# Four modulation tiles of each recurrent pair moved behind the branch output

### What is the reference?

```python
mod = cond @ w_ada[layer] + b_ada[layer]            # cond = silu(c): one row, 6 * 2048 columns
shift1, scale1, gate1, shift2, scale2, gate2 = split(mod, 6)
h = x * (1.0 + scale1) + shift1
...
# hybrid_mixer: stick-breaking attention beside a gated linear recurrence (HGRN2)
fgate = lb + (1.0 - lb) * sigmoid(hg_f)
o = hgrn2_chunk_scan(hg_q, 1.0 - fgate, log(fgate), hg_i)
o = o * rsqrt(mean(square(o), axis=-1) + RMS_EPS)
b_out = merge_heads(o) * hg_norm_g * silu(hg_g)
merged = sigmoid(gate_a) * (a_out @ w_branch_a) + sigmoid(gate_b) * (b_out @ w_branch_b)
y = merged @ w_out
x = layer_norm(ALPHA * x + (1.0 + gate1) * y)
h = x * (1.0 + scale2) + shift2
# then the PEER channel mixer: gathered experts, a second residual and layer norm
```

### What was edited?

All four modulation tiles of a pair are taken behind the pair's branch output (`s_bt`), in place of two ahead of the decay factors and two ahead of the scaling of the output. TensorE's wait for all branch outputs moves from ahead of the gate loop to the projection that reads them, and ScalarE, which writes work memory shared with the recurrent stage, gets that wait ahead of its gate loop.

```diff
@@ scalar engine, ahead of the gate loop
+            act_e.wait_ge(s_bt, 1 + PAIRS)
             with me.loop(GATES, 0) as i:
                 act_e.wait_ge(used[0], i + (1 + F_GATE[0] + 1))
                 act_e.wait_ge(s_am, 1 + i)
@@ tensor engine, gate loop
-            pe.wait_ge(s_bt, 1 + PAIRS)
             with pe.Fori(0, GATES) as i:
                 pe.wait_ge(loaded[0], i * 16 + (F_GATE[0] + 1) * 16)
                 pe.wait_ge(s_ea, 1 + i)
...
                 project_t(2, 2, attn_t, BRANCH_KT).then_inc(s_a, 1)
                 pe.wait_ge(s_bm, 1 + i)
+                pe.wait_ge(s_bt, 1 + PAIRS)
                 project_t(3, 2, hgrn_t, BRANCH_KT, BRANCH_KT).then_inc(used[2], 1)
@@ vector engine, one pair of the recurrent stage
                 last.then_inc(s_d, 1)
-                for r in range(2):
-                    ada_tile(r, sums, i * 4 + r, i * 2)
                 dve.wait_ge(s_x2, i * 2 + 2)
                 dve.wait_ge(s_hq, i + 1)
...
                     v.tensor_reduce(score_t[:, m], masked.rearrange("p l t -> p t l"), AX_X, ALU.add).then_inc(s_sc, 1)
-                for r in range(2):
-                    ada_tile(r, sums, i * 4 + (r + 2), i * 2 + 1)
                 dve.wait_ge(s_rs, i + 1)
...
                                 g_t.rearrange("p (h t) -> p h t", h=2), ALU.mult).then_inc(s_bt, 1)
+                for r in range(2):
+                    ada_tile(r, sums, i * 4 + r, i * 2)
+                for r in range(2):
+                    ada_tile(r, sums, i * 4 + (r + 2), i * 2 + 1)
```

### What does the profiler show before the change?

One profiled execution on the slowest core, in us unless ns is written; L12 is line 12 of the kernel. 1 busy time (PEld: TensorE's weight loads), 2 busy tenths in 40 slices (PEclk: granted clock), 3 DMA queues, 4 the chain that ended last, 5 costly groups with the idle time before them and its releaser, 6 DMA issues.

```text
span 2251.7 us, 27834 instructions
## 1 busy us (share of the span) xinstructions
PE 1922.9 (85%) x10667; PEld 1309.0 (58%) x10667; DVE 1353.5 (60%) x2003; ACT 385.2 (17%) x1010; POOL 801.0 (36%) x556
## 2 busy tenths in 40 slices
PE   4899899998999999999788878978875777787775
PEld 4788688887888888888555545555551111222111
DVE  7831278787444451137798889767775544555457
ACT  0122122121000000012232311634440000000001
POOL 1000000000000000003565445776786865666663
PEclk9999999999999999999899999989985898999997
DMA  9973365656557556318999999999999999999997
GB/s 386 424 293 113 149 261 205 280 226 258 224 230 292 224 224 261 141 73 301 343 370 417 410 416 411 407 412 395 393 399 381 392 416 413 398 405 415 400 394 285
DMA packets 104463, 722.47 MB, mean 321 GB/s; under 512 B 29950, under 2 KB 29982, under 8 KB 32046
## 3 DMA queue, kind: packets, MB, share of 16 engines
q0 software_dynamic: 78832, 465.61, 52.0%
q1 hardware_dynamic: 25522, 255.45, 28.5%
HBM read 858.38 MB, written 4.21 MB: 383 GB/s over the span
## 4 chain that ended last, share of the span: by engine, by line
PE 41%; DMA 33%; DVE 14%; issue 7%; POOL 3%; ACT 2%; SPq 0%; DVEq 0%; POOLq 0%
PE ps L858 21%; DMA arena<-expert_u,expert 13%; DMA arena<-expert_v,expert_q 12%; PE ps L866 10%; DMA mod_rows<-expert_v,expert_q 3%; DMA mod_rows<-expert_u,expert 3%; PE ps L882 3%; PE ps L1101 2%; POOL arena L535 2%; DVE work L1541 2%; DMA arena<-ada_early 2%; DVE buf_a L1541 2%; DVE mod_rows L1293 1%; PE ps L1135 1%; DVE work L1349 1%
## 5 line engine op out<-in xcount | busy, mean ns | idle before, releaser
L1541 DVE CUSTOM_DVE_ANT_0 work<-arena,buf_b 128x2048 f32<-128x2048 f32 x166 | 380.8, 2294 | 259.1 <-DMA arena<-expert_u,expert 258.3
L858 PE MATMUL ps<-buf_a,arena 128*128 128x256 f32 x1920 | 423.0, 382 | 6.1 <-DVE arena L1367 5.3
L1101 PE MATMUL ps<-arena,mod_rows 128*32 128x512 f32 x1648 | 248.1, 682 | 188.5 <-DMA arena<-expert_v,expert_q 157.4
L858 PEld LDWEIGHTS ps<-buf_a,arena 128*128 128x128 f32 x1920 | 366.9, 192 | 56.8 <-issue 6.7
L535 POOL DMA_INDIRECT arena<-expert_v,expert_q x206 | 333.7, 1620 | 159.5 <-PE ps L1101 87.7
L535 POOL DMA_INDIRECT arena<-expert_u,expert x205 | 286.9, 1400 | 182.0 <-DVE work L1541 77.2
L523 POOL DMA_DIRECT2D arena<-ada_late x32 | 16.9, 529 | 774.2 <-DVE mod_rows L1293 642.3
L1123 PE MATMUL ps<-arena 128*128 128x256 f32 x1024 | 263.4, 407 | 5.3 <-DMA arena<-dense_u 5.3
L1123 PEld LDWEIGHTS ps<-arena 128*128 128x128 f32 x1024 | 197.1, 201 | 121.0 <-issue 89.7
L1101 PEld LDWEIGHTS ps<-arena,mod_rows 128*32 128x32 f32 x1648 | 38.1, 114 | 301.5 <-DMA arena<-expert_v,expert_q 228.9
L698 ACT ACTIVATE work<-work 32x4 f32<-32x4 f32 (+3 forms) x320 | 66.4, 207 | 556.7 <-DVE work L1541 549.4
(11 more groups left out here) (256 smaller groups left out, 2092.4 us busy)
## 6 DMA issues: line engine op xcount, KB each, us to landing
arena<-weights SPq DMA_DIRECT2D x62, 2048.0 KB, 8.1
arena<-ada_late POOLq DMA_DIRECT2D x32, 2048.0 KB, 9.7
arena<-ada_early SPq DMA_DIRECT2D x16, 2048.0 KB, 17.9
arena<-dense_u SPq DMA_DIRECT2D x32, 1024.0 KB, 9.0
arena<-expert_v SPq DMA_DIRECT2D x32, 1024.0 KB, 9.2
arena<-w_early SPq DMA_DIRECT2D x8, 1536.0 KB, 9.9
arena<-expert_v,expert_q POOLq DMA_INDIRECT x206, 18.3
arena<-expert_u,expert POOLq DMA_INDIRECT x205, 18.2
```

Of the source, the lines that this page charges most:

```text
L858: last = mm(ps[:, bank, c * TOKENS:(c + 1) * TOKENS], ring[slot][:, first + k, c * P:(c + 1) * P], rhs[:, k, :], start=(k == 0), stop=(k = ...
L1101: last = mm(ps[j * GROUP:(j + 1) * GROUP, n // HEADS * QUADS + g, :], spread_w[n % 2][:, e, :], slot[:, j * QCOLS:(j + 1) * QCOLS], start= ...
L1541: v.tensor_tensor_reduce(out=products[n], in0=u_slot[s], in1=h2[:, n // HEADS], scale=1.0, scalar=0.0, op0=ALU.mult, op1=ALU.add, accum_ou ...
```

### How long did it take before?

| | before |
|---|---|
| time, median of 3 runs | 2248.87 us (2248.66 to 2249.47) |
| span of the profiled execution | 2251.7 us |
| PE (TensorE matmul) busy | 1922.9 us, 85% |
| DVE (VectorE) busy | 1353.5 us, 60% |
| ACT (ScalarE) busy | 385.2 us, 17% |
| POOL (GpSimd) busy | 801.0 us, 36% |
| chain that ended last, by engine | PE 41%, DMA 33%, DVE 14%, issue 7% |
| modulation tiles (L1293), 32 of 128x4096 | 143.4 us, 4482 ns each |
| loads of those tiles (L523), 2048 KB each | 32, median 9.7 us to landing |

### Faster or slower?

The edit cost 1.0% of the run time.

The kernel with the change took 2275.64 us (median of five runs, 2270.12 to 2275.89) against 2249.47 us before (2248.66 to 2255.15). The ratio is 1.0100, 95% interval 1.0089 to 1.0111: slower by about 1%, some 20 to 25 us. The forecast was 2259 us, so the direction was right and the size less than half of what came.

The account below looks back on a forecast made before the run. The prediction took TensorE to set the pace of the recurrent stage, with VectorE nearly level. New waits of 25 us less 15 us of vanished waits made 10 us slower, 2259 us, range 2251 to 2268 us.

Parts of the forecast that it names:

- What goes away: Recurrent stage: TensorE's four waits ahead of the transposes, 9.8 us, and 5.3 us at the first gate projection vanish, together 15.1.
- What comes: Recurrent stage: four tiles in a row through two slots bring the factors 9 us later, costing TensorE 25 us.
- the new wait: TensorE before the cross products of pairs two, three and four: 8.3 us each after 0.8 us to spare, 25 us.
- the row of four tiles: VectorE behind the output: two loaded tiles take 9.0 us, the third ends at 19.4, the fourth at 23.8 us.
- The slack of the gate work: VectorE between output and next gates: gate work began 11.4 us after the output, and would begin 12.4 us later.
- The output was taken to fall 0.7 us later: Pair's output against TensorE: falls later, adding 0.7 us to the delay of the next pair's gate work.
- the chain got 5.2 us back: Chain to the decay factors: without its two tiles and with the query copy out of the way, 4 us back.
- The way to the other side: Recurrent stage: reloads cost VectorE nothing, chain only some 2.5 us late per pair, about 2242 us; chance of faster 0.06.
- The range: Whole kernel: 2251 to 2268 us; fastest landing, 7.5 us, gives 4 us slower, slowest, 13.3, about 21.

### Why was the prediction right in direction and wrong in size?

**The main cause.** The change makes VectorE take four modulation tiles in a row between one pair's branch output and the next pair's gate work, through two slots. In the kernel after, the four take 27.1 us (327.1 to 354.2) for 18 us of work, because the third and fourth wait 4.85 and 4.17 us for loads that can be asked for only when a slot has been read. The gate work behind them has 9.7 to 11.4 us of slack, so the decay factors come late, and TensorE stands still 13.1 us ahead of the cross products of pairs two, three and four: 39.4 us in all, where the waits that the change removes come to 15.1. With the same four passes and no load between them, TensorE waited 4.1 us a pair and the kernel took 2246.5 us in place of 2275.6. So about 9 us of each wait are the loads, and some 4 us the plain work. With only two tiles behind the output, already loaded, and two left ahead of the factors, there was no such wait, and the kernel took 2230.9 us, 0.8% under the one before.

**What goes away: right.** The forecast said that the 9.8 us ahead of the transposes and the 5.3 us at the first gate projection would vanish. Both did. Moving the wait for the branch outputs, and no tile, made the recurrent stage 5.2 us shorter and the kernel 2244.4 us, so the second of the two is real and nothing later takes it back. With two of the tiles left ahead of the factors, where both waits are away and no new one has come, the recurrent stage was 19.3 us shorter than before, more than 15.1.

**What comes: the right mechanism, a term too small.** The forecast put the new wait at 8.3 us a pair, three times, after taking off 0.8 us that the factors had to spare because TensorE waited that long at the same place for a copy by ScalarE. That short wait now lies inside the long one, so the 13.1 us measured are 12.4 net. Three times the missing 4.1 us are 12 of the 16 us by which the loss of the recurrent stage was missed (309.4 us in place of 283.2, so 26.2, against a forecast of 10). The step that failed is above all the length of the row of four tiles, and smaller terms beside it:

- The row was put at 23.8 us and took 27.1: 3.3 us too little. The load of the fourth tile was taken at 9.7 us, the median landing of all tile loads in the kernel before. It landed 12.6 us after it was asked for, and ran at 12.8; the load of the third landed in 8.8. This was not new. In the kernel before, the loads asked for at 324.4, 394.5 and 464.9 us, some 4.6 us behind the other slot's load and with a weight chunk under way, had landed in 12.8, 12.7 and 12.7 us, and the ones ahead of them in 8.7 to 8.8; the median hid this. The fourth load was asked for at 337.0 us, while a weight chunk asked for at 335.3 and the rest of the third tile's load were under way. The Trainium skill, "DMA: Bandwidth & Descriptors", section "Issuing engines are not separate DMA queues", says that transfers asked for by different engines run on the same 16 DMA engines and interleave. The trace agrees with it: the weight chunk asked for at 321.0 us, with no tile load beside it, landed in 7.9 us, and the one asked for at 335.3, between two tile loads, in 13.1. No run here moved the weights alone, but in the kernel before two loads asked for 4.7 us behind the other slot's, where no chunk was under way yet (at 363.8 and 434.1 us), took 10.8 and 11.4 us.
- The slack of the gate work was read from one pair, 11.4 us. Over the three pairs that matter VectorE's waits for the gate's exponential in the kernel before were 32.3 us, 10.8 each: 0.6 us.
- The output was taken to fall 0.7 us later against TensorE; measured from the start of the next projections it was 1.1 us on average: 0.4 us.
- The projections that run beside the chain were taken at the length they had before, 42.6, 43.2 and 41.5 us. They took 41.4 each at a granted clock of 1.00, where the first two had 0.98 and 0.96 before, behind TensorE's waits ahead of the transposes. A faster TensorE comes to the factors sooner and waits longer for them: 1.0 us on average.

Against these, the chain got 5.2 us back from the tiles that no longer stand in it (26.4 us before, 21.2 after, from the reciprocal to the last factor), and not 4. The sum, 3.3 + 0.6 + 0.4 + 1.0 - 1.2 = 4.1 us a pair, is what was missing.

**The clock: not in the forecast.** Behind each of the three long waits the products ran at half clock for a few microseconds. The kernel after, the first 5 us of the products of the third pair:

```profile
456.10:461.00 4.90, 4.87 (x23) 4.87 (x24) 0.19 (x1) 0.38 (x1) 0.00 (x0) 0.50 0.00 0
```

0.50 is the lower of the engine's two levels, 1.2 GHz of 2.4. The stretches from the cross products to the next pair's projections took 25.7, 26.3 and 25.4 us where the first pair's, which had no long wait ahead of it, took 23.7: 6.3 us in all. The Trainium skill, "TensorE: Matmul & The Clock Gate", Part 1, says that the gated clock is the default and that activity releases it. The trace agrees: TensorE had done nothing for 13 us, and the clock was back at 1.00 in the next stretch (380.5 to 401.8 us, for the second pair). On the other side the three later projections became 3.1 us shorter, and the transposes, which had run slower behind their waits, 1.3 us. The first projections of the stage ran 2.1 us longer, at a clock of 0.93, for which no cause in the change was found; three other kernels of this case had it too. The sum of these, some 4 us, is the rest of the 16 us that were missed. The clock does not ask for so long a wait: in the kernel with the same four passes and no loads between them, TensorE waited only 4.1 us, and the stretches behind took 25.3, 25.2 and 25.9 us at 0.93, 0.93 and 0.90, which is 5.3 us in all over 23.7.

**The way to the other side.** The forecast's rival was that reloads cost VectorE nothing, 2242 us. The kernel without loads between the tiles took 2246.5 us, with waits of 4.1 us a pair (3.4 net of the copy's) where that sum had 2.5, and with the clock's cost on top. So the rival's arithmetic was near and its condition false, and the forecast was right to give it little: no load in the trace landed fast enough. The range, 2251 to 2268 us, was drawn from the fastest and the slowest landing with all else as before, so it had no room for less slack, a faster TensorE or the clock, and it was too narrow.

**Not the exponentials.** The tiles ahead of the factors also covered ScalarE's exponentials. With nothing there, two tiles ahead of the scaling and two behind the output, the factors were in time and the kernel took 2242.7 us. So uncovering them makes no factor late by itself. Where the chain is late already, they do count: in the kernel with the change VectorE waits 3.8 us a pair for them, and that is why taking 9 us of tiles out of the chain gave only 5.2 back.

**What stays open.** How much of the fourth load's 12.6 us is the weight chunk beside it, and how much the third tile's load ahead of it, was not tried; the 10.8 and 11.4 us of the two loads without a chunk at their start suggest that both count.

### What carries over to other kernels?

A stream through two slots has two tiles ready, and each further one in the same row waits for what is left of its load, here 4 to 5 us each. Count the tiles that fit in a gap by the slots that are full when the gap opens, not by the engine's idle time: here two fitted into 11 us and four took 27. When loads alternate, take the landing of the very load that is waited for and not the median of all. When background work is moved out of one critical place, spread it over the gaps of the loop, and check for each gap what stands behind it on the same engine. Size the new wait from the pace that the other engine will have once its own waits are gone.

### What did the runs show of the hardware?

A wait of 2.4 us of TensorE cost more than itself in two places: the next projection took 15.7 and 15.8 us at a granted clock of 0.93 and 0.89, where it takes 13.8 at 1.00. It is not so behind every such wait. With two tiles ahead of the scaling, waits of 2.5 us were followed by pairs of projections of 27.7, 27.7 and 29.4 us, so the clock fell at most behind one of the three. That is why taking away 15.1 us of waits gave 19.3 us of time. And the length of the wait said little about the price: three waits of 13.1 us were followed by 6.3 us of lost clock in all, three of 4.1 us by 5.3, and with no wait above 0.8 us, in the kernel with two tiles ahead of the factors and two behind the output, the same stretches took 23.7 us at 1.00.

The time of a 2 MB load depended on what was under way beside it. Of two tile loads asked for 4.6 to 4.7 us apart, with a weight chunk asked for between them, the first landed in 8.1 to 8.8 us and the second in 12.6 to 12.8, in the kernel before as in the one after.
